# Conditioning weights of a two-layer diffusion backbone issued from ScalarE's queue, and the opening's stages reordered

### What is the reference?

```python
s_c, s_cc = jax.nn.silu(c), jax.nn.silu(c_ctx)
for l in range(2):
    # w_ada[l] is 1024 x 6144: six conditioning vectors, each for c and for c_ctx
    sh1, sc1, g1, sh2, sc2, g2 = split(s_c @ w_ada[l] + b_ada[l], 6)
    sh1c, sc1c, g1c, sh2c, sc2c, g2c = split(s_cc @ w_ada[l] + b_ada[l], 6)
    h  = rmsnorm(x,  norm_attn_g[l]) * (1 + sc1)  + sh1
    hc = rmsnorm(xc, norm_attn_g[l]) * (1 + sc1c) + sh1c
    y, yc = parallel_mixers(h, hc, ...)      # both start with  h @ w_in[l], hc @ w_in[l]
    x = x + g1 * y
    x = x + g2 * peer_ffn(rmsnorm(x, norm_ffn_g[l]) * (1 + sc2) + sh2)
    # the context stream likewise, in layer 0 alone
# peer_ffn: queries @ peer_subkeys pick 128 experts for each token; their 8 KB rows are gathered
return rmsnorm(x, final_norm_g)
```

### Which lines change?

The first seven pieces of w_ada are issued by ScalarE as its first instructions, with no wait, and signal semaphores of their own; GpSimd begins with the eighth piece and no longer waits for the constants. The four products of vector 1 follow directly on those of vector 0, ahead of the turn of vector 0. The stage "tables" moves behind the last part of the first projection (chunk "qd").

```diff
     start = front(0, CTX, BOTH)
-    plan = [("consts",), ("wide", 0)] + start[:2] + [("tables",)] + modulation(0, (0,)) + products(0, 1)
-    plan += [("adae", 0, 1), start[2], ("adat", 0, 1), ("mod", 0, 1), start[3]]
+    plan = [("consts",), ("wide", 0)] + start[:2] + products(0, 0) + [("adae", 0, 0)] + products(0, 1)
+    plan += [("adat", 0, 0), ("adae", 0, 1), start[2], ("adat", 0, 1), ("mod", 0, 1), start[3]]
     for s in start[4:]:
         plan.append(s)
+        if s == ("in", 0, CTX, "qd", BOTH, PARTS - 1):
+            plan.append(("tables",))
...
+        first_in = [sem(f"first_in{m}") for m in range(len(STAGED))]
...
+        def staging(m):
+            _, l, n, q = ADAS[m]
+            v = a["w_ada"][l].rearrange("(k p) n -> p k n", p=P)
+            return (EXPERT[:, home(m), :].rearrange("p (k n) -> p k n", k=KP),
+                    v[:, q * KP:(q + 1) * KP, n * D:(n + 1) * D])
...                                             # SyncE, ahead of the pieces of w_in
-            sp.wait_ge(staged_in[STAGED[5]], 16)
+            sp.wait_ge(first_in[5], 16)
...                                             # GpSimd, staged(m0, m1)
-                if m0 == 0:
-                    pool.wait_ge(consts_in, CONSTS_ALL)
-                for m in range(m0, m1):
-                    _, l, n, q = ADAS[m]
+                for m in range(m0 if m0 else len(STAGED), m1):
...
-                    pool.dma_start(EXPERT[:, j, :].rearrange("p (k n) -> p k n", k=KP),
-                                   v[:, q * KP:(q + 1) * KP, n * D:(n + 1) * D]).then_inc(staged_in[j], 16)
+                    pool.dma_start(*staging(m)).then_inc(staged_in[j], 16)
...                                             # TensorE, ada
-                pe.wait_ge(staged_in[home(m)], 16 * landings(m))
+                if m < len(STAGED):
+                    pe.wait_ge(first_in[m], 16)
+                else:
+                    pe.wait_ge(staged_in[home(m)], 16 * (landings(m) - 1))
...                                             # ScalarE
             def consts(_):
+                for m in range(len(STAGED)):
+                    nc.scalar.dma_start(*staging(m)).then_inc(first_in[m], 16)
                 act.wait_ge(cols_set, 1)
```

More of the change, by code:

```diff
@@ L729, in staged @@
                         pool.wait_ge(used_dve, 4 * QUADS - 2 + j // 4 + 1)
-                    v = a["w_ada"][l].rearrange("(k p) n -> p k n", p=P)
-                    pool.dma_start(EXPERT[:, j, :].rearrange("p (k n) -> p k n", k=KP),
-                                   v[:, q * KP:(q + 1) * KP, n * D:(n + 1) * D]).then_inc(staged_in[j], 16)
+                    pool.dma_start(*staging(m)).then_inc(staged_in[j], 16)
                 pool.wait_ge(ada_filled, m1 // SPAN)
```

### What did one profiled run look like?

How to read it: one execution, slowest core, us unless ns; L and a number is a source line. 1 busy time by engine, 2 the same in 40 slices (tenths; PEclk the granted TensorE clock), 3 DMA queues, 4 the chain that set the end, 5 groups by cost and what they waited for, 6 DMA issues and landing times.

```text
span 2616.7 us, 26027 instructions
## 1 busy us (share of the span) xinstructions
PE 2070.5 (79%) x6888; PEld 1085.8 (41%) x6888; DVE 1834.1 (70%) x4176; ACT 1119.9 (43%) x3090; POOL 976.4 (37%) x916
## 2 busy tenths in 40 slices
PE   6997788778979877987767797878787887576765
PEld 2555444444435444534333343335553444333322
DVE  0147986896668779976979566544596786877776
ACT  2123474444337434734434623432244654433333
POOL 1013343333434433553433444320143343445453
PEclk8998888989999988999888898897988898889889
DMA  9588999999999999999999999993799999999997
GB/s 342 171 309 322 382 407 399 403 383 366 415 396 357 395 392 387 416 415 411 414 414 384 384 419 417 392 353 141 275 404 377 365 405 382 416 389 420 421 419 325
DMA packets 215704, 980.25 MB, mean 375 GB/s; under 512 B 17660, under 2 KB 75544, under 8 KB 117272
## 3 DMA queue, kind: packets, MB, share of 16 engines
q0 software_dynamic: 123648, 855.69, 80.2%
q1 hardware_dynamic: 91928, 123.05, 13.7%
HBM read 977.62 MB, written 1.05 MB: 374 GB/s over the span
## 4 chain that ended last, share of the span: by engine, by line
PE 32%; DVE 27%; DMA 22%; ACT 9%; issue 8%; POOL 1%; SPq 0%; POOLq 0%; DVEq 0%; ACTq 0%
DMA EXPERT<-in_peer_uv,FIX 19%; PE VS L1016 12%; PE PA L869 10%; DVE EXPERT L1636 9%; DVE ACC L1646 3%; DVE SCR L1270 2%; DMA WT<-in_peer_wq 2%; PE PA L897 2%; PE PB L937 2%; PE PB L793 1%; PE VS L822 1%; PE PA L946 1%; ACT L1209 1%; POOL EXPERT L701 1%; ACT WEI L1219 1%
## 5 line engine op out<-in xcount | busy, mean ns | idle before, releaser
L1016 PE MATMUL VS<-EXPERT,DIAG 128*128 128x512 f32 x2304 | 1170.3, 649 | 270.4 <-ACT DIAG L1224 267.7
L701 POOL DMA_INDIRECT EXPERT<-in_peer_uv,FIX x768 | 901.0, 1173 | 1090.6 <-PE VS L1016 737.5
L1636 DVE CUSTOM_DVE_ANT_0 EXPERT<-EXPERT,H 128x1024 f32<-128x1024 f32 x768 | 924.7, 1224 | 333.3 <-DMA EXPERT<-in_peer_uv,FIX 319.4
L1016 PEld LDWEIGHTS VS<-EXPERT,DIAG 128*128 128x128 f32 x2304 | 454.7, 208 | 851.0 <-issue 469.1
L1217 ACT ACTIVATE GEL<-DOT 128x1 f32<-128x1 f32 x768 | 155.2, 202 | 1036.3 <-DVE DOT L1636 1020.5
L869 PE MATMUL PA<-WT,HT 128*128 128x512 f32 (+2 forms) x720 | 296.6, 558 | 7.8 <-issue 4.7
L1646 DVE SCALAR_TENSOR_TENSOR ACC<-EXPERT,WEI,ACC 128x1024 f32<-128x1024 f32 x192 | 246.2, 1282 | 23.5 <-ACT WEI L1219 23.5
L1224 ACT ACTIVATE DIAG<-IDN,WEI 128x128 f32<-128x128 f32 x576 | 231.3, 402 | 59.9 <-PE VS L1016 42.1
L1219 ACT ACTIVATE WEI<-GEL,GATE 128x1 f32<-128x1 f32 x768 | 226.3, 295 | 24.9
L1006 PE MATMUL PB<-HT,WT 128*128 128x128 f32 (+1 forms) x1472 | 210.0, 303 | 31.8 <-issue 30.6
L1006 PEld LDWEIGHTS PB<-HT,WT 128*128 128x128 f32 x1472 | 203.1, 214 | 56.7 <-issue 54.3
(11 more groups left out here) (147 smaller groups left out, 1690.5 us busy)
## 6 DMA issues: line engine op xcount, KB each, us to landing
EXPERT<-in_w_ada POOLq DMA_DIRECT2D x48, 1024.0 KB, 12.1
WT<-in_peer_wq SPq DMA_DIRECT2D x92, 512.0 KB
WT<-in_w_in SPq DMA_DIRECT2D x48, 512.0 KB
WT<-in_w_out SPq DMA_DIRECT2D x48, 512.0 KB
EXPERT<-in_peer_uv,FIX POOLq DMA_INDIRECT x768
WT<-in_w_in SPq DMA_DIRECT2D x16, 384.0 KB
WT<-in_w_in SPq DMA_DIRECT2D x16, 288.0 KB
WT<-in_mla_wq_up SPq DMA_DIRECT2D x4, 512.0 KB
```

The costliest lines, as they stand in the source:

```text
L701: pool.indirect_dma_start(out=EXPERT[:, j, :], out_offset=None, in_=a["peer_uv"], in_offset=bass.IndirectOffsetOnAxis(ap=FIX[:, par, j:j + ...
L1016: ins = nc.tensor.matmul(VSUM[n][:, :], DIAG[:, i, :], EXPERT[:, j, D + n * W:D + (n + 1) * W], start=first, stop=last_one)
L1636: nc.vector.tensor_tensor_reduce(out=EXPERT[:, j, 0:D], in0=EXPERT[:, j, 0:D], in1=H2[:, b % HB, :], scale=1.0, scalar=0.0, op0=ALU.mult, ...
```

### What were the times without the change?

| | |
|---|---|
| median of 3 runs | 2610.15 us (2603.77 to 2618.08) |
| span of the profiled execution | 2616.7 us |
| PE / DVE / ACT / POOL busy | 79% / 70% / 43% / 37% |
| chain that ended last, by engine | PE 32%, DVE 27%, DMA 22%, ACT 9%, issue 8% |
| DMA moved | 980.25 MB, mean 375 GB/s |
| PE busy in 0 to 20, 20 to 40, 40 to 60, 60 to 80 us | 4.42, 14.68, 15.78, 20.00 us |
| granted clock in the same stretches | 1.00, 0.74, 0.83, 1.00 |

### Faster or slower?

About level: a run takes 0.42% more time than it did.

| | before | changed |
|---|---|---|
| median | 2610.1 us (20 runs, 2603.77 to 2620.82) | 2621.39 us (20 runs, 2609.89 to 2628.1) |
| ratio to before, 95% interval | | 1.0042 (1.0029 to 1.0054) |
| span of the profiled execution | 2616.7 us | 2617.9 us |
| context rows landed, by the first instruction that waited for them | 18.68 us | 35.68 us |
| last product of vector 1 ended | 37.91 us | 33.21 us |

The change costs 11 us in the median. The two profiled executions lie only 1.2 us apart, less than the scatter of single runs (17 us over the 20 of before), so the whole span of one trace says nothing on a cost of this size. A milestone early in the trace says more: by the first gather the changed kernel is 10.8 us behind.

What follows compares the result with a forecast made beforehand. The first 45 us were taken as bound by conditioning weights at about 400 GB/s, then the 7.15 us chain behind vector 1's last product. The projection starting 6 to 7 us earlier gave 7 us off 2610: 2603 us, range 2592 to 2612.

Steps and rivals of the forecast that it cites:

- The queues are filled from 3 us instead of 10.5, worth 3 to 4 us: Opening DMA: between 3 and 10.5 us queues moved 120 to 250 GB/s; filled to 400, 1.2 to 1.5 MB more.
- The last product ends near 32 us: Vector 1's products: 11 MB, 27.5 us at 400 GB/s, begun at 3 to 4 us, ends near 31; last products at 32.
- 6 to 7 us of gain: First input projection: claimed to start near 39 us instead of 45.06, 6 to 7 us earlier.
- The 7.15 us from the last product to the first projection stay: Chain behind vector 1's last product, from 37.9 us to the first projection at 45.06: 7.15 us, claimed unchanged.
- The products of vector 1 stood ready before, so running them back to back is a gain: TensorE, from 31.42 us: 32 matmuls claimed no longer to wait behind vector 0's copy and turn and the sub-keys' copy.
- The gain is handed on to the first gather and the end: After the first projection TensorE is fed until 75 us, so the opening's gain passes through attention and picks to first gather.
- The strongest way to the other side: Opening: constants and context rows share engines with 7 MB of weights; constants near 18 us, lower clock; 2618 us. Slower by over 0.5%: 0.06.

### Why was the prediction wrong?

The forecast was 2603 us, 7 us less than before; the measured median is 2621.4, 11 us more, a ratio of 1.0042 (1.0029 to 1.0054).

**The main cause.** The context rows, 1 MB from SyncE's queue, landed at 35.68 us instead of 18.68. ScalarE takes their statistics before it copies out the first conditioning vector, so the first input projection started at 55.07 us instead of 45.06, and the first gather at 226.8 instead of 216.0. The changed kernel with nothing else altered but the rows issued ahead of the tables shows it: the rows landed at 15.32, the projection started at 44.18 and the kernel took 2612.5 us, which can't be told from before (ratio 1.0006, 0.9989 to 1.0023). That is 9.4 us less than the changed kernel, give or take 5.5. The trace of a second kernel agrees from the other side: with the weights left on GpSimd's queue, the new order of stages, and the rows held back to 36.40, the projection started at 55.77, against 48.31 with the new order alone. Its time, 2618.6 us (ratio 1.0033, 1.0015 to 1.0050), is slower than before, but not told apart from the 2614.1 of the order alone.

**Why the rows were late.** The seven weight pieces were queued from 0.74 to 5.74 us, beside SyncE's constants and before the last tables and the rows (issued from 8.66). While two queues had work they got packets in equal number, not bytes: 466 against 462 between 12 and 18 us. SyncE's queue held small constants and tables ahead of the rows, 450 bytes a packet on average between 6 and 12 us against 3.9 KB for the weights. So the tables, which the new order needs only after the first projection, and which are 0.7 MB, held up the rows, which are needed first. GpSimd's refills, issued from 15 us on and moving from 18 us on, were a third queue. With the early issue and the old order of stages, where the first refill came at 28.05 us, the rows landed at 27.13; no run varied the refills alone.

Point by point:

- *The queues are filled from 3 us instead of 10.5, worth 3 to 4 us.* The first half held: 383 to 407 GB/s from 3 us on. The worth was misread: between 3 and 10.5 us the kernel before had moved 12 to 252 GB/s, 1.13 MB in all, and not 120 to 250, so that filling it to 400 is 1.9 MB or 4.7 us. It paid nothing, as the gain went to weights and not to what the chain came to wait for.
- *The last product ends near 32 us.* 33.21, close, but by luck: the weights got the bytes that the rows were kept waiting for. With the rows ahead of the tables it ended at 35.98, 1.9 us before the 37.91 of the kernel before. So the 6 to 7 us of gain were not there to be had in this order either: that kernel's projection started 0.9 us earlier than before, and its first gather no earlier (216.4 against 216.0).
- *The 7.15 us from the last product to the first projection stay.* This is the step that failed. They became 21.9 us (33.21 to 55.07), because the sum counted 11 MB as one pool that is served until the last product and never asked when the rows land within it. The path from the rows to the projection was on the chain of waits before, too: their statistics and scaling on ScalarE from 18.68 us, then the copy of vector 0 from 29.02 (start us, us, what):

```profile
18.68 0.73 ACT SCR L1087 x2
...
29.02 0.48 ACT EXPERT L1078
```

  There it cost nothing that was seen: with the order alone changed no product waited for that copy, and the last one ended no sooner. In the changed kernel the same statistics and scaling, 8.35 us from 35.68 to 44.03, began after the last product had ended and stood ahead of all that was left. Whether a copy of vector 0 ahead of the statistics would have hidden part of them, no run shows.
- *The products of vector 1 stood ready before, so running them back to back is a gain.* They did not all stand ready: SyncE's first load of w_in, which waits for the sixth of the eight pieces, was issued at 29.56 us, and with the order alone changed the products waited for the seventh until 32.86 and for the eighth until 35.94. There the last product still ended at 37.87 us (37.91 before), and the projection started 3.25 us later (48.31): the turn of vector 0 now stood behind the last product, and TensorE, which had waited between pieces, had a granted clock of 0.50 in 38 to 46 us instead of 0.88. The time of that kernel was 1.0018 of before (0.9999 to 1.0037), so the loss is seen in the trace and is likely, not certain, in the time.
- *The gain is handed on to the first gather and the end.* The handing on held, with the sign turned: 10.0 us late at the projection, 10.8 at the first gather, 11.3 at the end.
- *The strongest way to the other side:* weights crowding the constants and the rows was named, with two wrong prices. The constants came at 10.27 us, not 18, and were no limit; the rows, given no date at all, were. The lower clock for the first projection cost nothing more: its first 32 matmuls took 16.09 us after, and 16.88 before (30.61 for 64 less 13.73, which 32 of them take at the full clock). So the 2618 us named there lies near the measured time by terms that did not come true.

What stays open: from the start of the projection to the first gather pass 170.9 us in the kernel before and 171.7 to 172.6 in those with changed queue or order. The turn of the sub-keys within the projections is a candidate for part of it, but with that turn back in its old place and only the issue early the stretch was still 171.75 us; no run isolates the rest. Each kernel's opening is known from one trace.

### What carries over to other kernels?

Before a large load is moved to an earlier time or another queue, list every transfer that is in flight beside it and the instruction that each one releases; then date each landing on its own, by packets and not by bytes. The load that the next engine in order waits for goes first in its queue, and tables needed later go behind it: exchanging those two here was worth 9.4 us, give or take 5.5, of the 11 lost. In a kernel whose runs scatter by 17 us, a milestone early in one trace says more of a change in the opening than the span does.

### What did the runs show of the hardware?

- Three queues on the same 16 engines shared them by packets. With the rows ahead of the tables all three had work from 24 to 30 us, and got 296, 297 and 294 packets, while their bytes were ten to one (queue of GpSimd, of ScalarE, of SyncE; packets, MB, share of the 16 engines):

```profile
q0 software_dynamic: 296, 1.15, 48.5%
q10 hardware_dynamic: 297, 1.15, 48.3%
q1 hardware_dynamic: 294, 0.11, 7.4%
```

  In the changed kernel it was 351, 351 and 182 in the same stretch, the last being the queue that ran dry (it moved 0.68 MB there and nothing in 30 to 36). The Trainium skill, "DMA: Bandwidth & Descriptors", section "Issuing engines are not separate DMA queues", says that loads started by the scalar, sync or gpsimd engine run on the same 16 engines and interleave; here the total agrees, some 400 GB/s with one issuer or with three.
- An issuing instruction took longer where its own queue had much waiting: SyncE's issue of the small table IOTA took 2.07 us in the changed kernel and 3.49 us with the rows ahead of it, against 0.47 us before, and the issue of the rows began at 8.66 us in the changed kernel instead of 6.61. Full engines alone did not do it: at 29.56 us in the kernel before, with the engines at some 400 GB/s and nothing waiting on SyncE's queue, five of its issues took 2.43 us together. That the backlog is the reason is argued from these rows; no run varied it alone.
